# Modulation by channel halves: the second half multiplied on TensorE, and the first unit's products in another order

## What was changed

w_ada is loaded for the first channel half of all eight row blocks, between the second four loads of x, and for the second half behind the first weights. DVE adds up the first half only. The second half is multiplied on PE, row block by row block, with column k of `c_act` as the moving operand, and summed in PSUM. The blocks of x are turned in another order and other banks, and the evictions are shared out anew between ACT and DVE. The first unit computes its products in the order 0, 3, 2, 5, 1, 4, 6; h12 and the second buffer of h21 change places for the first token half. The functions `job`, `bank`, `copied_at` and the like carry that order to the waits.

```diff
-FIRST_ORDER = (0, 1, 2, 3, 5, 4, 6)
-TURN_BANK = ((0, 1, 2, 3, 4, 5, 0, 1, 2, 3, 2, 3, 4, 0, 1, 2), tuple(q % 5 for q in range(16)))
-WHOLE = 4
-ADA_GROUPS = (((4, 5), (6, 7)), ((4, 5, 6), (7,)))
+FIRST_ORDER = (0, 3, 2, 5, 1, 4, 6)
+TURN_ORDER = ((0, 1, 2, 3, 8, 9, 10, 11, 4, 5, 6, 7, 12, 13, 14, 15), tuple(range(16)))
+TURN_BANK = ((0, 1, 2, 3, 2, 3, 4, 5, 4, 5, 0, 1, 0, 1, 0, 1), tuple(q % 5 for q in range(16)))
+ADA_GROUPS = ((0, 1), (2, 3), (4, 5, 6), (7,))
...
+def job(n):
+    u, j = divmod(n, PER)
+    return (u, FIRST_ORDER[j]) if u == 0 else (u, j)
...
+def bank(n):
+    u, j = job(n)
+    return j % 2 if u == 0 else n % 2
...
@@ SyncE: loads
-            for k in range(WHOLE):
-                load_ada(k)
-                load_x(0, 4 + k)
-            for k in range(WHOLE, KD):
+            for k in range(KD):
                 load_ada_half(0, k)
+                if k in (1, 3, 4, 5):
+                    load_x(0, 4 + (1, 3, 4, 5).index(k))
             load_w1(0)
+            for k in range(2):
+                load_ada_half(1, k)
             load_w2(0)
-            for k in range(WHOLE, KD):
+            for k in range(2, KD):
                 load_ada_half(1, k)
             load_w2(1)
...
@@ ScalarE
+            act.wait_ge(mod_ready, 1)
+            for q in (0, 2):
+                evict(0, q)
+            for kk in range(2):
+                high_h(0, kk)
+            for q in (8, 10):
+                evict(0, q)
             high(0)
-            act.wait_ge(mod_ready, 1)
             for kk in range(2):
-                for q in (2 * kk, 2 * kk + 1):
-                    evict(0, q)
-                high_h(0, kk)
-            for q in (8, 9):
-                evict(0, q)
+                high_h(3, kk)
             for n in range(1, LEAD):
                 high(n)
-            for q in (10, 11):
+            act.wait_ge(mod_ready, 2)
+            for q in (12, 14, 4, 5):
                 evict(0, q)
...
@@ VectorE
-            for k in range(WHOLE):
+            for k in range(KD):
                 add_ada(k)
-                norm_x(0, 4 + k)
-            for k in range(WHOLE, KD):
-                add_ada_half(0, k)
+                if k in (1, 3, 5, 6):
+                    norm_x(0, 4 + (1, 3, 5, 6).index(k))
+            finish_mod(0)
+            dve.wait_ge(mod_ready, 1)
+            for q in (1, 3, 9, 11):
+                evict(0, q)
             low(0)
-            finish_mod(0)
-            for k in range(WHOLE, KD):
-                add_ada_half(1, k)
             for kk in range(2):
                 low_h(0, kk, 0, operand_part(0, kk))
-            low(1)
+            for kk in range(2):
+                t1(0, kk)
+            for kk in range(2):
+                low_h(3, kk, 0, operand_part(3, kk))
+            for n in range(1, LEAD):
+                low(n)
             finish_mod(1)
...
@@ TensorE
-            def modulate(m):
-                pe.wait_ge(ada_used, KD + m * (KD - WHOLE))
+            def modulate_first():
+                pe.wait_ge(ada_used, KD)
                 pe.wait_ge(ones_set, 3)
-                for s in range(2):
-                    for y in range(KD * s + KH * m, KD * s + KH * m + KH):
-                        last = mm(gb[m][:, y:y + 1], ada_acc[:, y * P:(y + 1) * P], ones[:, :], start=True, stop=True)
+                for y in mod_columns(0):
+                    last = mm(gb[0][:, y:y + 1], ada_acc[:, y * P:(y + 1) * P], ones[:, :], start=True, stop=True)
                 last.then_inc(mod_summed, 1)
+
+            def modulate_second(k):
+                pe.wait_ge(ada_in[4 + ada_group(k)], 16 * len(ADA_GROUPS[ada_group(k)]))
+                for y in mod_columns(1):
+                    last = mm(gb[1][:, y:y + 1], ada[k][:, y * P:(y + 1) * P], c_act[:, k:k + 1],
+                              start=(k == 0 and y == KH), stop=(k == KD - 1), skip_group_check=True)
+                if k == KD - 1:
+                    last.then_inc(mod_summed, 1)
...
-            for q in range(6):
+            for q in TURN_ORDER[0][0:6]:
                 turn_x(0, q)
-            modulate(0)
-            for q in range(6, 12):
+            modulate_first()
+            for k in range(KD):
+                modulate_second(k)
+                if k < 4:
+                    for q in TURN_ORDER[0][6 + 2 * k:8 + 2 * k]:
+                        turn_x(0, q)
+            for q in TURN_ORDER[0][14:16]:
                 turn_x(0, q)
-            modulate(1)
...
-                if n == 0:
-                    for q in range(12, 16):
-                        turn_x(0, q)
```

More of the change, by code:

```diff
@@ L51, with place, bank_before, copied_at @@
 LEAD, RING = 3, 4
-FIRST_ORDER = (0, 1, 2, 3, 5, 4, 6)
-TURN_BANK = ((0, 1, 2, 3, 4, 5, 0, 1, 2, 3, 2, 3, 4, 0, 1, 2), tuple(q % 5 for q in range(16)))
-WHOLE = 4
+FIRST_ORDER = (0, 3, 2, 5, 1, 4, 6)
+TURN_ORDER = ((0, 1, 2, 3, 8, 9, 10, 11, 4, 5, 6, 7, 12, 13, 14, 15), tuple(range(16)))
+TURN_BANK = ((0, 1, 2, 3, 2, 3, 4, 5, 4, 5, 0, 1, 0, 1, 0, 1), tuple(q % 5 for q in range(16)))
 COLS = 64
-ADA_GROUPS = (((4, 5), (6, 7)), ((4, 5, 6), (7,)))
-EVICT_V = ((4, 5), (0, 1, 2, 3, 8, 9, 10, 11))
-EVICT_A = ((0, 1, 2, 3, 8, 9, 10, 11, 6, 7, 12, 13, 14, 15), (4, 5, 6, 7, 12, 13, 14, 15))
+ADA_GROUPS = ((0, 1), (2, 3), (4, 5, 6), (7,))
+EVICT_V = ((1, 3, 9, 11, 13, 15), (0, 1, 2, 3, 8, 9, 10, 11))
+EVICT_A = ((0, 2, 8, 10, 12, 14, 4, 5, 6, 7), (4, 5, 6, 7, 12, 13, 14, 15))
 OUT_SLOT = {0: 3, 2: 6, 1: 7, 3: 8}
+FIRST_OUT = {0: 5, 1: 6, 2: 7, 3: 8}
 COPIED, SUMMED = (0, 2, 3, 6), (1, 4, 5)
+SUM_OF = {0: 1, 2: 4, 1: 5}
+def job(n):
+    u, j = divmod(n, PER)
+    return (u, FIRST_ORDER[j]) if u == 0 else (u, j)
+def place(u, j):
+    return FIRST_ORDER.index(j) if u == 0 else j
+def bank(n):
+    u, j = job(n)
+    return j % 2 if u == 0 else n % 2
+def bank_before(n):
+    same = [m for m in range(max(0, n - PER), n) if bank(m) == bank(n)]
+    return same[-1] if same else None
+def copied_at(u, j):
+    return 4 * u + 1 + sum(place(u, i) < place(u, j) for i in COPIED)
+def summed_at(u, j):
+    return 3 * u + 1 + sum(place(u, i) < place(u, j) for i in SUMMED)
+def out_slots(u):
+    return FIRST_OUT if u == 0 else OUT_SLOT
+def out_unit(n, b):
+    for u in (0, (n - OUT_SLOT[b]) // PER):
+        if 0 <= u < UNITS and PER * u + out_slots(u)[b] == n:
+            return u
+    return None
 ATTENTION = ((50, 60), (284, 71))
@@ L129, in __init__ @@
         for u in range(UNITS):
-            for b in OUT_SLOT:
+            for b in out_slots(u):
                 self.o_free[u, b] = last[b]
@@ L183, in trunk @@
         sb = tensors(ctx, "")
-        h_hi, h_lo = [sb("h_hi0", [P, KH, TG], F32R)], [sb("h_lo0", [P, KH, TG], F32R)]
+        h_hi, h_lo = ({j: sb(f"{name}{j}", [P, KH, TG], F32R) for j in FIRST_ORDER[0:2]} for name in ("h_hi", "h_lo"))
         with ExitStack() as zero:
             ada = [zero.enter_context(nc.sbuf_tensor(f"A_ada{k}", [P, 2 * D], F32)) for k in range(KD)]
-        h_hi += [sb(f"h_hi{j}", [P, KH, TG], F32R) for j in range(1, PER)]
-        h_lo += [sb(f"h_lo{j}", [P, KH, TG], F32R) for j in range(1, PER)]
+        for j in FIRST_ORDER[2:]:
+            h_hi[j], h_lo[j] = sb(f"h_hi{j}", [P, KH, TG], F32R), sb(f"h_lo{j}", [P, KH, TG], F32R)
         w1 = sb("w1", [P, KH, 2 * P])
@@ L230, in trunk @@
             two = lambda a: quarter(x_all[:, a:a + 2, :].rearrange("p a n -> p (a n)"))
-            h12, h22, t2 = two(0), two(2), two(4)
-            operand = (h11, h21, t2, h11, h12, h22, h21)
+            h22, t2 = two(2), two(4)
+            quarters = ((h11, two(0), h21, h22), (h11, h21, two(0), h22))
+            operand = [(a, b, t2, a, c, d, b) for a, b, c, d in quarters]
             row_in, row = ada_acc[:, 0:D], ada_acc[:, D:2 * D]
@@ L352, in evicted, with rows_of_h, turned_at @@
             return h_by_a, half * len(EVICT_A[0]) + EVICT_A[half].index(q) + 1
-        def rows_of_h(q):
-            return (h11, h21, h12, h22)[q // 4][:, q % 4, :]
+        def rows_of_h(half, q):
+            return quarters[half][q // 4][:, q % 4, :]
+        def turned_at(half, q):
+            return 16 * half + TURN_ORDER[half].index(q) + 1
         def last_in_bank(half, q):
-            turns = [(m, r) for m in range(half + 1) for r in range(q if m == half else 16)]
+            turns = [(m, r) for m in range(half + 1) for r in TURN_ORDER[m]]
+            turns = turns[:turns.index((half, q))]
             same = [(m, r) for m, r in turns if TURN_BANK[m][r] == TURN_BANK[half][q]]
@@ L365, in ada_half, with ada_group @@
             return ap.rearrange("p (s c) -> p s c", s=2)[:, :, m * TG:(m + 1) * TG]
+        def ada_group(k):
+            return [k in ks for ks in ADA_GROUPS].index(True)
         def hi_count(half, j, kk):
@@ L690, in _ @@
                 load_x(0, t)
[L692 to L693 removed]
             def load_ada_half(m, k):
[L696 to L702 removed]
```

(155 more changed lines are left out.)

18 lines of the change are left out of this document (9 added, 9 removed).

## What the kernel has to compute

```python
mod = silu(c) @ w_ada + b_ada                 # c (1, 1024), w_ada (1024, 3072)
shift, scale, gate = split(mod, 3)
h = rmsnorm(x, g_pre) * (1.0 + scale) + shift # x (1, 2048, 1024)
p = h @ w_in                                  # w_in (1024, 8704)
# four token mixers on columns of p: pooling, HGRN2, short convolution, differential attention
# merged = sum over the mixers of sigmoid(gates) * (y @ w_merge); out = merged @ w_out
# result = x + gate * rmsnorm(out, g_post)
```

## The kernel as it stood

| | us |
|---|---|
| median of 3 runs | 2372.1 (2370.85 to 2379.08) |
| the profiled execution's own time | 2368.83 |
| its span in the trace | 2367.0 |
| PE busy | 2228.6 (94%) |
| DVE busy | 1452.9 (61%) |
| ACT busy | 1166.9 (49%) |
| POOL busy | 846.7 (36%) |

### Its profile

The page is one execution under the profiler, slowest core; times in us unless marked ns, Lnnn a source line. Parts: engine busy times, 40 slices in busy tenths (PEclk is TensorE's granted clock), DMA queues, the critical chain, the costliest instruction groups (busy, mean ns, idle before and its releaser), DMA issues. The chain is left out here.

```text
span 2367.0 us, 35153 instructions
## 1 busy us (share of the span) xinstructions
PE 2228.6 (94%) x11573; PEld 1852.3 (78%) x11573; DVE 1452.9 (61%) x2649; ACT 1166.9 (49%) x2448; POOL 846.7 (36%) x747
## 2 busy tenths in 40 slices
PE   4798999999999999999999999999999968899998
PEld 3687788877777778787888888888888856787886
DVE  7765777748788785435776766444555435375571
ACT  5643566635465453444666565344535244444351
POOL 1222333326565661121222222123434216254452
PEclk7899999999999999999999999999999989999999
DMA  7878888778778778856666474588778766555561
GB/s 270 294 228 304 275 255 263 233 259 296 264 267 283 255 245 303 309 146 213 186 184 176 149 206 143 176 282 254 232 241 259 222 247 234 169 214 195 186 227 62
DMA packets 336940, 544.82 MB, mean 230 GB/s; under 512 B 26592, under 2 KB 216448, under 8 KB 331904
## 3 DMA queue, kind: packets, MB, share of 16 engines
q1 hardware_dynamic: 306528, 432.56, 54.6%
q10 hardware_dynamic: 30240, 110.11, 14.6%
HBM read 326.04 MB, written 221.77 MB: 231 GB/s over the span
## 5 line engine op out<-in xcount | busy, mean ns | idle before, releaser
L1790 PE MATMUL gb<-h_hi,w_both 128*128 128x512 f32 x1904 | 779.3, 409 | 53.6 <-ACT o L1013 28.1
L1792 PE MATMUL gb<-h_hi,w_both 128*128 128x512 f32 x1904 | 751.4, 395 | 0.0
L1791 PE MATMUL gb<-h_lo,w_both 128*128 128x512 f32 x1904 | 749.3, 394 | 0.0
L1790 PEld LDWEIGHTS gb<-h_hi,w_both 128*128 128x128 f32 x1904 | 362.2, 190 | 134.3 <-issue 64.4
L1792 PEld LDWEIGHTS gb<-h_hi,w_both 128*128 128x128 f32 x1904 | 361.2, 190 | 78.8
L1791 PEld LDWEIGHTS gb<-h_lo,w_both 128*128 128x128 f32 x1904 | 362.9, 191 | 66.1 <-issue 0.2
L1013 ACT ACTIVATE o<-gb 128x512 f32<-128x512 f32 x272 | 161.6, 594 | 342.6 <-PE gb L1792 296.0
L1078 ACT ACTIVATE C_prob<-C_sc,C_negm 128x512 f32<-128x512 f32 (+3 forms) x320 | 198.4, 622 | 222.3 <-DVE C_negm L1412 214.4
L881 POOL TENSOR_TENSOR C_prob<-C_prob,C_cf 128x512 f32<-128x512 f32 (+3 forms) x160 | 159.0, 1018 | 368.7 <-DVE C_cf L1434 364.0
L1324 DVE TENSOR_TENSOR o<-gb,o 128x512 f32<-128x512 f32 x204 | 140.2, 687 | 216.3 <-PE gb L1792 205.0
L1314 DVE TENSOR_TENSOR w_both<-w,w_both 128x512 fp32r<-128x512 f32 x190 | 171.1, 901 | 148.2 <-ACT w_both L990 148.1
(11 more groups left out here) (236 smaller groups left out, 3730.3 us busy)
## 6 DMA issues: line engine op xcount, KB each, us to landing
wS_scratch<-w_both SPq DMA_DIRECT2D x210, 512.0 KB, 3.8
w_both<-wS_scratch ACTq DMA_DIRECT2D x210, 512.0 KB, 4.6
w<-in_w_in_dram SPq DMA_DIRECT2D x76, 512.0 KB, 5.2
gT_scratch<-o SPq DMA_DIRECT2D x128, 256.0 KB, 4.8
D_gate<-gT_scratch SPq DMA_DIRECT2D x32, 1024.0 KB, 4.9
pT_scratch<-o SPq DMA_DIRECT2D x80, 256.0 KB, 4.3
D_wm_stage<-wm_scratch SPq DMA_DIRECT2D x32, 640.0 KB, 6.1
C_qt<-qB_scratch SPq DMA_DIRECT2D x128, 128.0 KB, 3.5
```

What stands on the lines that cost most here:

```text
L1790: mm(to, hi[:, k, :], h_hi[j][:, k, :], start=(fresh and k == 0), stop=False, skip_group_check=True)
L1791: mm(to, hi[:, k, :], h_lo[j][:, k, :], start=False, stop=False, skip_group_check=True)
L1792: last = mm(to, lo[:, k, :], h_hi[j][:, k, :], start=False, stop=(k == KH - 1), skip_group_check=True)
```

## Forecast, written ahead of the run

TensorE was taken to bound the kernel nearly everywhere, except ahead of the first products, where it waits for the modulation. The first unit ending 17 us late, less 1 us given back, gave likeliest 2388 us, range 2375 to 2397.

## Measured

Run time went up by 0.87%.

| | before | after |
|---|---|---|
| median of 5 runs each, us | 2373.23 (2370.85 to 2379.08) | 2390.73 (2388.58 to 2392.64) |
| ratio | | 1.0087, 95% interval 1.0072 to 1.0101 |
| profiled execution's own time, us | 2368.83 | 2391.05 |
| its span, us | 2367.0 | 2389.3 |
| PE busy, us | 2228.6 | 2255.3 |

The kernel became slower by 17.5 us between the medians and by 22.3 us between the two profiled spans. The ratio, 0.87% or about 20.6 us, lies between the two; 19 further runs of the kernel before, beside the experiments, had a median of 2369.44 us, so 17.5 us is rather too little.

The account below looks back on a forecast made before the run.

Parts of the forecast that it names:

- Main cause: Ahead of product 0: eight sets of one-column matmuls on TensorE take 28.6 us; product 0 starts near 75 us, 29 us later.
- Clock: TensorE during the one-column matmuls: granted clock stays at 0.50, that is 1.2 GHz, throughout.
- the strongest case for the other side: Full clock during the sets: 15 us, turns 5, product 0 near 56 us, 2367 us in all; no separate chance given.
- First modulation: Start-up, first channel half: ready about 2 us earlier, near 36 us instead of 38, then evicted by two engines.
- First unit: First seven products: about 28 us instead of 39, as VectorE works ahead; end near 103 us, 17 us late.
- Given back: Behind the first unit, at TensorE-bound pace: little of the delay comes back, 1 us taken off.
- Total: Whole kernel: 17 us late less 1 us, likeliest 2388 us; chance of slower by over 0.5% 0.68.

## Looking back

### Why the prediction was right, and the step that was wrong

- Main cause, forecast and found. The second channel half of the modulation was moved to TensorE as eight sets of one-column matmuls, and the sets stand ahead of the first product. They took 27.4 us where one set took 1.84 us before; product 0 moved from 46.6 to 74.1 us. With these sets alone put into the kernel before, it took 1.0088 times the old time, the change as a whole 1.0087 times; with seven of the eight sets left out of the changed kernel the ratio was 1.0011. The forecast had 28.6 us for the sets and product 0 near 75 us; it let the second half start at about 35 us, and the first set began at 37.1 us, so part of that nearness is two small errors of opposite sign.
- Clock, right. The forecast held that TensorE stays at 1.2 GHz during the sets. With the sets put into the kernel before, the record shows 0.50 over all of 45 to 72 us, with TensorE without a gap. The profile of the change itself prints 1.00 for that time, which the durations refute: 16 instructions took 3.41 us there, and 1.84 us where the clock was truly full. The sets at the full clock, the strongest case for the other side, did not come. It would not have given the gain either: it had product 0 at 56 us, the first unit done at 81 us and a time of 2367 us, and with seven of the eight sets left out product 0 did start at 56.0 us, yet the second unit began at 94.1 us and the kernel took 2372.6 us.
- First modulation, slightly wrong. It was to be ready 2 us earlier, since fewer bytes and additions stand ahead of it. It was ready at 37.84 us, where it had been at 37.93 us; on the way VectorE waited 4.17 us for the load of three row blocks that come under one semaphore. That this wait ate the gain is read from the timeline, and no run took it away. The faster evictions and splits bought nothing either, as TensorE was not free.
- First unit, the term that was mis-sized. VectorE would have much of its work done by product 0, so the first unit was to take 28 us instead of 39 and end near 103 us. It took 38.7 us (74.1 to 112.8 us). Products 0 to 2 did run faster, and product 3 began only 16.2 us late instead of 27.5 us. Then TensorE waited for VectorE, 6.05 us ahead of product 4 and 6.56 us ahead of product 6 (counted from 0), and the delay was 26.4 us again; without these two waits the unit's 38.7 us would be 26.1 us. VectorE was busy for 22.95 of the 23 us up to 98 us; during the second wait it also waited itself, 1.88 us for ScalarE. The work that hangs on the second modulation still had to be done behind it: from the end of the second modulation to the second unit it was 38.5 us in the kernel before, 41.2 us in the changed one, 40.6 us with seven of the eight sets left out and 40.5 us with the sets alone in the kernel before; it is a reading of the traces, and no run took VectorE's work away. The second modulation moved by 23.7 us, from 47.9 to 71.5 us, and the end of the first unit, at +26.4 us, moved with it. The forecast sized the unit without adding up what VectorE still had ahead of it at that point. Some of VectorE's instructions were also drawn out while POOL worked beside them (a pair took 4.49 us, and 2.35 us alone), but the kernel before has such a pair too (4.51 us), so that is no part of what the change added. That two pairs of neighbouring products share a PSUM bank was not the cause either: with two products exchanged, so that neighbours were always in different banks, the ratio was 1.0089, and TensorE waited 11.5 us for split operands in place of 12.8 us for additions.
- Given back, the other mis-sized term. The forecast took off 1 us; between the second unit's start (+26.4 us) and product 469 (+23.3 us) it was 3 us, and the spans differ by 22.3 us. Where each step of it comes from has not been isolated.
- Total. 17 us less 1 us were forecast; 17.5 us between the medians, 20.6 us by the ratio and 22.3 us between the spans were measured. That 2388 us came so near to 2390.7 us is in part luck: about 10 us too few for the first unit stand against 2 to 3 us too few given back and 1 us too many for the start of product 0, and the forecast was counted from 2372.1 us, where 19 further runs of the kernel before have a median of 2369.44 us.

Another part of the delay is not the length of the sets: with seven of them left out product 0 still began 9.4 us later than before, as the last turned blocks ahead of it wait for the second modulation, which VectorE finishes behind two operands' splits. By the end of the kernel only 2.2 us of this were left. Whether the sets would have done better behind product 0 was not tried.

### What to carry to other kernels

An engine that idles during a start-up phase is not free for work of any length at any time: see when the idle time ends and when the new work can begin, and add up the queue that then stands ahead of the engine's first critical instruction. Here TensorE's 14 us of idle time ended at 32.1 us and the sets began at 37.1 us, so 27.4 us of one-column matmuls took the place of one set of 1.84 us right ahead of the first product. Each of them has a weight load of its own for a single column; over 13 us with nothing but sets, the weight loads kept their part of TensorE busy for all 13.00 us.

Then ask what the first unit of work really hangs on. Here it ended 38.5 to 41.2 us behind the second modulation in all six kernels, whether the first product began at 46.6 or at 74.1 us. And when a wait names a bank or an operand, look at the queue of the engine that frees it before changing the order: here another order changed mainly the name of the wait.

### What the runs showed of the hardware

- The clock on the page of the profile can be wrong ahead of the first recorded change. The change's profile prints 1.00 up to 78 us, yet its matmuls of 512 columns come every 0.43 us until 77.7 us and every 0.23 us from 78.1 us on, and a set takes 3.41 us, as at the recorded 0.50 of the run that put the sets into the kernel before. So the mean that it gives, 0.984, is too high. The Trainium skill warns of this in "TensorE: Matmul & The Clock Gate", section "Seeing it yourself": clock events in a trace are not to be trusted one by one. The traces here agree, with the durations just named.
- One-column matmuls did not raise the clock in the 27 us that they ran. With the sets put into the kernel before, 27 us of them without a gap ended at the granted clock at which they began, 0.50. With seven sets left out of the change, TensorE ran turned blocks of 128 columns from 38.71 to 44.1 us; the clock was at 0.51 on the mean until 42.6 us and at 1.00 for the set that began at 44.09 us (windows of that run):

```profile
38.70:42.60 3.90, 3.89 (x19) 3.90 (x20) 2.15 (x3) 3.90 (x6) 0.00 (x0) 0.51 0.90 214
44.00:46.00 2.00, 1.93 (x19) 1.84 (x17) 1.98 (x2) 0.00 (x0) 0.00 (x0) 1.00 0.65 262
```

Turned blocks do not always suffice. With the sets in the kernel before, they kept TensorE busy for 2.51 of the 3 us from 40 to 43 us, and the clock stayed at 0.50 behind them. In the kernel before the same blocks, 2.52 of the 3 us, were followed by 0.93 on the mean. A level once reached did not have to last either: the one set there ran at 1.00 until 46.6 us, and the first product behind it, with TensorE busy without a gap, had 0.51. The windows of the kernel before:

```profile
40.00:43.00 3.00, 2.52 (x12) 2.00 (x11) 2.86 (x3) 2.97 (x5) 0.00 (x0) 0.50 0.86 197
43.00:45.00 2.00, 1.47 (x12) 1.03 (x10) 2.00 (x3) 2.00 (x4) 0.00 (x0) 0.93 0.00 0
...
46.60:50.00 3.40, 3.40 (x10) 2.74 (x10) 3.12 (x7) 2.03 (x4) 1.04 (x1) 0.51 0.38 154
```

- VectorE's instructions of two SBUF operands are drawn out while POOL computes. In the changed kernel a pair of splits took 2.35 us with POOL idle and a pair of the same form 4.49 us with POOL busy (timeline of VectorE, the second split of that pair once more by itself, then POOL):

```profile
78.08 2.35 DVE L1439 TENSOR_TENSOR h_lo<-A_x_all,h_hi 128x1024 fp32r<-128x1024 f32 x2
...
87.34 4.49 DVE L1439 TENSOR_TENSOR h_lo<-A_x_all,h_hi 128x1024 fp32r<-128x1024 f32 x2
```

```profile
89.55 2.28 DVE L1439 TENSOR_TENSOR h_lo<-A_x_all,h_hi 128x1024 fp32r<-128x1024 f32 x1
```

```profile
34.41 1.26 POOL L916 TENSOR_TENSOR s<-w 128x512 f32<-128x512 f32 x1
...
86.48 2.07 POOL L912 TENSOR_TENSOR w<-w,w 128x512 f32<-128x512 f32 x1
88.62 2.12 POOL L916 TENSOR_TENSOR s<-w 128x512 f32<-128x512 f32 x1
```

The Trainium skill, "SBUF — State Buffer", section "SBUF: two separate sides", says that VectorE with two SBUF inputs and a GpSimd (POOL) instruction that reads SBUF hold a shared pair of ports as an exclusive lock, each for a whole instruction. The rows agree. POOL's first instruction ends at 88.55 us and VectorE's first split some 1.1 us later; POOL's second ends at 90.74 us and VectorE's second split at 91.83 us, again 1.1 us later, about what one split takes alone. POOL was drawn out too: its second instruction took 2.12 us here, and 1.26 us at 34.41 us, where VectorE was idle. POOL's times are the rougher ones.
